# Level transposes of a triangular inverse moved from TensorE to VectorE, and one product moved to GpSimd

## The edit

Z and its products get a layout in which the column half is head XOR direction (`TIMES_X`, `HEADS_X`). VectorE transposes Z into X in 32x32 blocks with three instructions a level (`turn_z`), X has two buffers, and TensorE's transposes of Z and ScalarE's copies of X are gone. The product `kh` is made by GpSimd, in its list ahead of the masks. Gates, VectorE's small work and some transposes stand elsewhere in the lists.

```diff
 @block.gpsimd
+    def inverse_decayed_k(i):
+        pool.wait_ge(exps, i + 1)
+        if i > 1:
+            pool.wait_ge(transposed, NT_ * (i - 2) + 2)
+        nc.gpsimd.tensor_tensor(kh[i % 2][:, :], inp[i % 2][:, KD_, :], inv[:, :], ALU.mult).then_inc(kh_ready, 1)
+
+    inverse_decayed_k(0)
     for i in range(NCH):
+        if i + 1 < NCH:
+            inverse_decayed_k(i + 1)
         pool.wait_ge(a_kept, i + 1)
         for n in range(NL):
 ...
 @block.scalar, decays(i)
     if i:
         act.wait_ge(operands, 3 * i)
+        act.wait_ge(kh_ready, i)
 ...
-    def keep_x(i, n):
-        act.wait_ge(x_psum, NL * i + n + 1)
-        nc.scalar.copy(X[:, :], bX[:, :]).then_inc(x_kept, 1)
 ...
 @block.vector
+    def turn_z(i, n):
+        if n:
+            dve.wait_ge(z_kept, NL * i + n)
+        else:
+            dve.wait_ge(init, i + 1)
+        if i or n > 1:
+            dve.wait_ge(z_psum, NL * i + n - 1)
+        z, x = grid(Z[i % 2][:, :]), grid(X[(NL * i + n) % 2][:, :])
+        nc.vector.transpose(x[:, 0, :, :], z[:, 0, :, :])
+        for d in range(2):
+            a, b = slice(64 * d, 64 * d + 64), slice(64 - 64 * d, 128 - 64 * d)
+            m = nc.vector.transpose(x[b, 1, :, :], z[a, 1, :, :])
+        m.then_inc(x_kept, 1)
 ...
-        inverse_decayed(i + 1, kh, KD_)
-        decay(i + 1)
+    turn_z(i, 4)
     keep_q(i, 4)
     if more:
         start_inverse(i + 1)
+        turn_z(i + 1, 0)
         keep_rb(i + 1)
+        decay(i + 1)
 ...
 @block.tensor, q_level(n)
-    run(qz, HEADS, a_l[:, n, :], Z[v], TIMES).then_inc(q_psum, 1)
-    if i or n:
-        pe.wait_ge(x_kept, N + n)
 ...
-    transpose(bX, Z[v]).then_inc(x_psum, 1)
+    run(qz, HEADS, a_l[:, n, :], Z[v], TIMES, lay_rhs=TIMES_X).then_inc(q_psum, 1)
 ...
     q_level(0)
-    pe.wait_ge(operands, 3 * (i + 1))
+    pe.wait_ge(kh_ready, i + 1)
     pe.wait_ge(rb_v, i + 1)
     run(bF, TIMES, kh[v], ar[v], HEADS).then_inc(pair_gram, 1)
+    gate(i + 2, 0)
     z_level(0)
-    gate(i + 2, 0)
```

## The computation

```
z_rwkv -> r, k, v, decay w, a, b per head            # the front stage
S_t = S_{t-1} * w_t + (S_{t-1} a_t) b_t^T + v_t k_t^T
y_t = S_t r_t                                        # both directions, then summed, normed, gated
```

## The kernel as it stood

| | |
|---|---|
| median of the runs | 4370.56 us |
| profiled execution, its span | 4363.58 us, 4361.4 us |
| busy over the whole span: TensorE, VectorE, ScalarE, GpSimd | 96%, 48%, 25%, 6% |
| busy within 900 to 1000 us (wkv): TensorE, VectorE, ScalarE, GpSimd | 98.91, 42.95, 42.89, 26.61 us of 100 |
| granted TensorE clock there | 1.00 |
| one chunk, from one `z1` of VectorE to the next (915.62, 941.64) | 26.02 us |

### Its profile

The page is one execution under the profiler, slowest core; times in us unless marked ns, Lnnn a source line. Parts: engine busy times, 40 slices in busy tenths (PEclk is TensorE's granted clock), DMA queues, the critical chain, the costliest instruction groups (busy, mean ns, idle before and its releaser), DMA issues. The chain is left out here.

```text
span 4361.4 us, 65818 instructions
## 1 busy us (share of the span) xinstructions
PE 4170.4 (96%) x24680; PEld 2288.7 (52%) x24681; DVE 2092.9 (48%) x4759; ACT 1071.6 (25%) x1831; POOL 277.3 (6%) x326
## 2 busy tenths in 40 slices
PE   9999999998999999989999899999899997999997
PEld 6555446776444688854555444444444454444443
DVE  4564464444422421233665545555556446455455
ACT  2364223444210011111554000000346331000002
POOL 0000002222000010110000000000000000000000
PEclk9999999999999899999999899999999998999999
DMA  2301155332332399951115588888411144898886
GB/s 88 152 27 31 30 215 150 90 90 64 121 119 73 135 389 368 369 214 39 40 56 201 195 316 345 311 338 325 167 39 34 58 159 183 311 350 314 320 341 241
DMA packets 411749, 807.86 MB, mean 185 GB/s; under 512 B 140944, under 2 KB 276112, under 8 KB 378640
## 3 DMA queue, kind: packets, MB, share of 16 engines
q1 hardware_dynamic: 382496, 704.01, 43.9%
q0 software_dynamic: 16848, 61.35, 4.9%
q10 hardware_dynamic: 12192, 39.46, 2.3%
HBM read 682.77 MB, written 121.63 MB: 184 GB/s over the span
## 5 line engine op out<-in xcount | busy, mean ns | idle before, releaser
L3167 PE MATMUL ec0e_pg<-ec_wg,ec0e_xT 128*128 128x512 f32 x1024 | 442.1, 592 | 1.5 <-ACT ec0e_xT L3234 1.5
L3167 PE MATMUL ec1e_pg<-ec_wg,ec1e_xT 128*128 128x512 f32 x1024 | 442.1, 592 | 1.5 <-ACT ec1e_xT L3234 1.5
L3167 PEld LDWEIGHTS ec0e_pg<-ec_wg,ec0e_xT 128*128 128x128 f32 x1024 | 194.5, 190 | 246.3 <-issue 246.3
L3167 PEld LDWEIGHTS ec1e_pg<-ec_wg,ec1e_xT 128*128 128x128 f32 x1024 | 194.5, 190 | 246.1 <-issue 246.1
L3186 PE MATMUL ec0e_py<-late_wd,ec0e_hidT 128*128 128x512 f32 x512 | 227.8, 598 | 8.4 <-DVE ec0e_hidT L3278 8.4
L3186 PE MATMUL ec1e_py<-late_wd,ec1e_hidT 128*128 128x512 f32 x512 | 226.2, 595 | 7.8 <-DVE ec1e_hidT L3278 7.8
L3516 PE MATMUL lrui_pA<-lrui_xT,lrui_w 128*128 128x512 f32 x512 | 221.3, 592 | 1.4 <-DVE lrui_xT L3669 1.4
L785 PE MATMUL front_pz<-h_h_all,h_w 128*128 128x512 f32 x480 | 209.5, 594 | 3.2 <-PEq L91 3.2
L3186 PEld LDWEIGHTS ec0e_py<-late_wd,ec0e_hidT 128*128 128x128 f32 x512 | 96.5, 191 | 137.2 <-issue 137.2
L3186 PEld LDWEIGHTS ec1e_py<-late_wd,ec1e_hidT 128*128 128x128 f32 x512 | 95.9, 190 | 135.7 <-issue 135.7
L3278 DVE STREAM_TRANSPOSE ec0e_hidT<-ec0e_hid 32x128 f32<-32x128 f32 x512 | 155.0, 303 | 15.6 <-DVE ec0e_hid L3295 5.1
(11 more groups left out here) (682 smaller groups left out, 6787.6 us busy)
## 6 DMA issues: line engine op xcount, KB each, us to landing
ec_wg<-in_moe_w_gate_up_dram SPq DMA_DIRECT2D x256, 1024.0 KB, 8.2
late_wd<-in_moe_w_down_dram SPq DMA_DIRECT2D x256, 512.0 KB, 8.8
moe_wb<-in_w_dram SPq DMA_DIRECT2D x32, 1024.0 KB, 13.4
h_h_all<-in_w_dram SPq DMA_DIRECT2D x32, 1024.0 KB, 13.0
yb<-mlaa_zero SPq DMA_DIRECT2D x1, 16384.0 KB, 43.1
moe_w2b<-in_w_dram SPq DMA_DIRECT2D x16, 1024.0 KB, 12.5
mixed_mixT<-in_w_dram SPq DMA_DIRECT2D x16, 1024.0 KB, 12.4
yb<-ahead_rows ACTq DMA_DIRECT2D x32, 512.0 KB, 7.0
```

The costliest lines, as they stand in the source:

```text
L3167: return nc.tensor.matmul(pg[:, b, :], xT[:, k, :], wg[:, k, b * HALF:(b + 1) * HALF], start=k == 0, stop=k == KD - 1)
```

## Expected

The prediction took the wkv stage as bound by TensorE, busy 98.91 of 100 us. From 4370.6 us it took 39 for transposes and added 66 for TensorE's wait: 4397 us, 8 times in 10 within 4380 to 4414 us.

## Measured

New time over old: 1.0127, so slower.

The changed kernel takes 4425.93 us (median of 4 runs, 4422.23 to 4428.95), the kernel before 4370.02 us in the same comparison: a ratio of 1.0127 with a 95% interval of [1.0113, 1.0141]. That is 55.9 us slower. The profiled execution took 4426.09 us, its span is 4424.3 us. The forecast was slower, by 27 us, and the time lies above its range.

What follows compares the result with a forecast made beforehand.

Steps and rivals of the forecast that it cites:

- the chain from ScalarE's copy pp: Before q_level(0): TensorE idles 4.7 us until pp, two exponentials, kh and the first mask are done; 14 chunks, 66 us lost.
- Five transposes of 0.49 us in 16 chunks: Transposes of Z taken off TensorE in the wkv stage: 0.49 us each, five per chunk, 39 us gained.
- the bound of 1.8 us: VectorE's three transposes a level: at most 0.6 us each, under 1.8 us of about five, beside TensorE's other work.
- the sum itself: Whole kernel: 4370.6 us less 39 for transposes plus 66 for TensorE's wait gives 4397 us.
- the moved gates: Among the levels: with gates moved, some levels may wait for Z's copy; given nothing in the sum.
- its rival: At q_level(0): exponentials ready before from_state ends, stall mostly hidden, 39 us gain stays, about 4332 us; chance of faster 0.09.

## Afterwards

### Why the prediction was right about the way and wrong about the size

**The main cause.** The change is slower because kh of the next chunk stands ahead of this chunk's masks in GpSimd's list. TensorE therefore waits for the first mask in 15 chunks, 65.6 us in all, and behind each wait it works at a lower clock (0.50 to 0.70 on average over the next 5.6 us), which costs 34.6 us more. With the two swapped on GpSimd (the masks first) and nothing else altered, the kernel took 0.9956 of the time of the kernel before [0.9943, 0.9969], where the changed kernel takes 1.0127 [1.0113, 1.0141].

**The wait was found by the right mechanism; that its total fits so well is partly luck.** The prediction followed the chain from ScalarE's copy pp over the two exponentials, kh and the mask, and gave it 4.7 us in 14 chunks, 66 us. The trace has 4.3 us of idle time in 14 chunks. It also has a wait in chunk 0, of 5.4 us, which the prediction had left out: chunk 1's exponentials come first there as well, and they wait for chunk 1's load. The 65.6 us in 15 waits meet the predicted total because a wait that was put 0.4 us too long makes up for the one left out.

**The gain was found and sized rightly.** Five transposes of 0.49 us in 16 chunks were to give TensorE 39 us back. With the masks first, where the clock is full throughout, TensorE was busy in this stage for 374.5 us; before the change it was 413.1 us. The difference is 38.7 us. VectorE's three transposes took 1.33 us a level, under the bound of 1.8 us.

**The step that failed** is the sum itself (4370.6 - 39 + 66 = 4397 us): it priced a wait of TensorE at its own length. It had no term for the granted clock behind a wait. In one chunk of the changed kernel the granted clock was 1.00 up to the wait, 0.83 in it, 0.51 for 5.6 us behind it, and 1.00 again for the rest of the chunk; its two levels are 2.4 and 1.2 GHz. The Trainium skill, "TensorE: Matmul & The Clock Gate", section "What's actually happening", says that the clock is halved after TensorE has been idle and is given back when it works; the trace agrees. The missing term is 34.6 us: TensorE's busy time was 409.0 us in the changed kernel and 374.5 us with the masks first, for the same instructions. That is 2.3 us for each wait of 4.4 us on average.

That it is the clock, and not the DMA traffic of the same moment, was shown by filling the wait with spare matmuls. The mask came as late as in the changed kernel, the DMA engines were busy for 0.82 of the 5.6 us behind it, and the work there ran at a clock of 1.00. The kernel then took 1.0051 of the time before [1.0039, 1.0063], some 33 us less than the changed kernel. The other way round, with kh put ahead of the masks in the kernel before, the DMA engines were busy for at most 0.02 of the 4 us behind seven of the waits, and the clock was 0.57 to 0.59.

**The sum, put right**, for this stage: transposes -38.7 us, idle time +62.7 us (83.9 us after, 21.2 us before, as span less TensorE's busy time), half clock +34.6 us; together +58.6 us. The stage is 434.3 us before and 493.0 us after, 58.6 us longer, and the kernel 55.9 us. The first and the last term are told apart by TensorE's busy time with the masks first (374.5 us).

**What the prediction set to nothing.** It gave the moved gates nothing. In the changed kernel this could not be seen, but it was wrong: with the masks first, putting the gates back to their old places cost about 26 us (1.0015 [1.0006, 1.0024] against 0.9956). In the stage 19.3 us of that are TensorE's busy time, at a mean granted clock of 0.97 instead of 1.00: again the cost lay in the clock behind a wait. And its rival, a hidden wait that leaves the full 39 us as a gain (4332 us), was too bright even with the wait gone. With the masks first, only 19 us remained, because a further wait of 12.8 us appeared: VectorE's rb, a masked copy out of the PSUM tile that TensorE writes next, stood behind three transposes and behind an add that the masks beside it stretched from 0.69 to 1.65 us. With rb put ahead of the transposes the kernel took 0.9931 [0.9918, 0.9945], 4337.7 us. Some 9 us of the 39 are still missing there. In the profiled executions TensorE's idle time in the stage was 5.8 us longer than before the change (27.0 against 21.2); where the rest went was not tried.

**What stays open.** The kernel before with kh moved to GpSimd ahead of the masks (and ScalarE's exponentials ahead of its first copy of X, which that order needs) took 1.0208 [1.0193, 1.0223], 91 us more, where 15 waits of the same length and the same clock cost per wait would give 100 (65.2 + 34.6). Its profile shows why it is less: in the stage TensorE's idle time rose by only 54.8 us (76.0 against 21.2), as small waits of the kernel before went away, and its busy time by 28.4 us (441.6 against 413.1), as the clock was back at 1.00 within 4 us behind seven of the waits, in the changed kernel behind two. That is 83.2 us; some 8 us more lie outside the stage and were not pursued. Nor is it known why the clock came back sooner behind some waits than behind others.

### What to carry to other kernels

Before an operation is moved to an engine with free time, go through that engine's list in order: whatever stands behind the new operation also waits for its inputs, and GpSimd with 6% of busy time became the engine that stopped TensorE. Price a wait of TensorE with what comes behind it: read the granted clock of the stretch after the wait, and if it falls, count the work of that stretch at the lower clock. Work that only fills (the gates here) belongs between a producer on another engine and its consumer, and has to be placed anew when the producer changes.

### What the runs showed of the hardware that was not expected

VectorE and GpSimd held each other up. An add of two SBUF tiles on VectorE (128x512, f32) took 0.69 us alone and 1.65 us at the median while GpSimd multiplied two SBUF tiles; holding the masks back until the add was done brought it to 0.69 us in every one of 16 chunks. A mask beside it took 1.72 us, where the shortest took 1.26. VectorE's operations on PSUM in the same stretches kept their 0.69 us, and so did its transposes their 0.45 us. The Trainium skill, "SBUF — State Buffer", section "SBUF: two separate sides", says that such an operation of VectorE and one of GpSimd hold a shared pair of ports for the whole instruction, and the later one waits; the trace agrees, as the add's extra 0.96 us is less than one mask.

The clock also fell without a wait of 4.3 us. With kh behind the masks on GpSimd and the gates at their old places, TensorE was busy for 1.03 us of a stretch of 2.30 us, and the next 2.70 us ran at a granted clock of 0.52.
